# The first mixer for tile 0 alone ahead of the first gather, the search in quarters, tile 1's heads among the search's steps

## The chip, the core and the metric

The kernel runs on one core of a Trainium2 chip. A core has TensorE (PE), VectorE (DVE), ScalarE (ACT), GpSimd (POOL) and SyncE (SP), each with its own queue of instructions, and 16 DMA engines. Times are microseconds on the device, the lower the better.

## The reference

Two transformer blocks over 256 tokens of width 1024, all in float32. What matters here is the beginning, layer 0 of the first block:

```python
mix = mlstm_mixer(x, a_w_in, a_b_if, a_hn_g, a_w_out)     # 8 heads, causal over 256 tokens
x = layer_norm(DN_ALPHA * x + mix, ln_g[0, 0], ln_b[0, 0])
x = layer_norm(DN_ALPHA * x + peer_ffn(x, ...), ln_g[0, 1], ln_b[0, 1])
```

The mixer projects x to q, k (8 heads of 64), v (8 heads of 128), two gates a head and an output gate of 1024; per head it forms weights exp(...) under a causal mask, multiplies them with q k^T, sums over v, divides by a denominator, normalises each head, multiplies with the sigmoid of the output gate and projects by a_w_out.

`peer_ffn` finds 16 experts for each of 8 heads and each token: two lists of 128 scores (queries times sub-keys), the top 16 of each, the top 16 of their sums, and from these an index into a table of 16384 rows and a softmax gate. For each token it then takes 128 rows of u (1024 floats each), forms act = gelu(u . x), takes 128 rows of v and sums gate * act * v. The index depends on x behind the mixer.

## The kernel before

The 256 tokens are two tiles of 128 (tt = 0, 1), tokens on partitions. The experts' rows are gathered by GpSimd with one indirect DMA for each of the 128 picks of a tile (L924): 128 rows of 4 KB, 0.52 MB. There are eight passes, (layer, tile, u or v), of 128 gathers each, in one list, into 12 row slots (ROWS) in turn; a gather waits until the slot's last row was used (L912 to 936). For each pass GpSimd waits for `picks_ready`: once before the first 64 gathers of a u pass, once before the others. VectorE uses a u row by one product with a running sum (L969), a v row by one multiply-add (L973); in the passes 1, 3 and 5 TensorE takes every second run of four rows.

The code is cut into phases, at whose ends the engines meet (`end_phase`). VectorE's program is written by hand in order: `gather_begin(n)` opens a pass, `gather_some(k)` puts the next k rows of it at that place, so that a row stands in front of a wait.

Weights come through a ring of 3 slots of 2 MB. One list (`stream`) gives their order; SyncE walks it (L514 to 549), for each block waits until the slot's last content was read, and issues the load. The 23 loads of small parameters stand in front of block 3 (L527). In front of the block `keys0` it waits for BVEC and issues the bias rows' store to memory (L535), 1.5 MB. Results of TensorE go to 6 banks in turn (`job`); a bank has to be free again before its next job.

- Phase `mlstm` (L584): both tiles. TensorE forms q, k, v, then in a loop over 8 heads (L681) the weights' exponents `w`, q k^T `s`, and the sums over v `n`, with pieces of the output gate of both tiles between them; ScalarE takes exp, GpSimd masks (L864) and takes powers (L371), VectorE multiplies (L819) and normalises each head (L830 to 846). A transpose of the sub-keys follows (`pe_keys`, L564), then the transpose of tile 0's result.
- Phase `peer_route` for layer 0 (L1107): TensorE projects tile 0 by a_out, turns tile 1's result, projects half of it (`second_out(0)`, L1258), turns X of tile 0, and makes queries and scores of tile 0 in four groups of four lists; `second_out(1)` stands behind the second. VectorE normalises tile 0, then `picks(0)` (L1220) searches each group's lists for 16 values (`best8`, L1132), and after the second and the last group picks the pairs of half of the heads (`pick_half`, L1247; `best_pairs`, L1141), whose last instruction writes IDX (L1198). In front of the third group it normalises tile 1; behind it it begins pass 0. `step_done` puts a row in front of two waits in three. TensorE then makes tile 1's queries; their scores and search stand in the next phases, among the v rows.

Of the kernel before, what the change touches and what calls it, by code (L numbers as in the profile page):

```python
# [26 lines left out]
P = 128  # L27
# [70 lines left out]
def build(nc, a, consts, cwhere, scratch, out):  # L98
    ctx = ExitStack()
    with ctx:  # L100
# [91 lines left out]

        def enter(key, ap):
            place[key] = n = len(stream)
            stream.append(ap)
            slot_no.append(n % RING if not last_gather else (n - last_gather[0] + RING) % (RING + MORE))
            slot_use.append(slot_no[:n].count(slot_no[n]))
# [316 lines left out]
        def store_and_load(block):  # L514

            @block.sync
            def _(sp):
# [4 lines left out]
                for n, ap in enumerate(stream):  # L522
# [4 lines left out]
                    if n == RING:  # L527
# [18 lines left out]
                    elif n >= RING:  # L546
# [37 lines left out]
        def mlstm(block, st, KEYT):  # L584
            QT = sb("QT", [P, MH // 2, T], F32, st)
            KT = sb("KT", [P, MH // 2, T], F32, st)
            VA = sb("VA", [P, TT, MH, MV + 1], F32, st)
            OG = sb("OG", [P, TT, D], F32, st)
            GA = sb("GA", [MH, 8, T], F32, st)
            IG, GF, LN, CUM, GM, MM, NM, NMT = (GA[:, i, :] for i in range(8))  # L590
            ONE8 = sb("ONE8", [MH, T], F32, st)
            GTOK = sb("GTOK", [P, TT, 2 * MH], F32, st)
            GTS = sb("GTS", [P, TT, MH], F32, st)
            EMS = sb("EMS", [P, TT, MH], F32, st)
            DN = sb("DN", [P, MH, TT], F32, st)
            WT = [sb(f"WT{i}", [P, 384], F32, st) for i in range(2)]
            PT = [sb(f"PT{i}", [P, 384], F32, st) for i in range(2)]
            BST = sb("BST", [P, TT, 6], F32, st)
            MV2 = sb("MV2", [P, MH, TT, 2], F32, st)
            VR = sb("VR", [P, MH, TT], F32, st)  # L600
            NMR = sb("NMR", [P, MH, TT], F32, st)
            sel = con("sel", MH)
            GATE_PIECES = [((0, 1), (2, 3))] + [((2 * h + 2,), (2 * h + 3,)) for h in range(1, 7)] + [((), ())] * 2
            GATE_TAKEN = {1: ("og00",), 2: ("og01",), 4: ("og10",), 6: ("og11",)}

            @block.tensor
            def _(pe):
# [38 lines left out]
                def output_gate(pieces):  # L646

                    for x in pieces:
                        cb, tt, part = x // 8, x // 4 % 2, x % 4
                        name = f"og{cb}{tt}"  # L650
                        if x % 8 == 0:
                            pe.wait_ge(*landed(f"a_og{cb}"))
                        w = slot_of(f"a_og{cb}")
# [453 lines left out]
        def peer_route(block, st, l, tiles, tag, KEYT=None):  # L1107
# [253 lines left out]
            def _(dve):  # L1361
# [7 lines left out]
                if l == 1:  # L1369
                    dve_sums(beside)  # L1370
# [1370 lines left out]
```

## Time and profile before

| | us |
|---|---|
| median of 3 runs | 2295.28 (2287.59 to 2300.78) |
| profiled execution, its own time | 2298.92 |
| its span in the trace | 2297.2 |
| busy PE / DVE / ACT / POOL | 1539.9 / 1445.2 / 322.7 / 990.0 |
| gather queue: MB, share of 16 DMA engines | 536.94, 61.1% |
| the rest from SyncE's queue | 223.64, 27.5% |

The busy time is over the whole span; a matmul row "x16" counts 16 records, two for each product in float32. In the timelines a line gives the start in us from the span's beginning, the duration, and in brackets how long the engine was idle before and what ended that.

### The profile page before, as it was taken

The page shows a single profiled execution, that of the slowest core. Times are in us where ns is not written, and L with a number is a line of the kernel's source. Part 1 is how long each engine was busy: PE and PEld are TensorE (multiplying, and loading weights), DVE is VectorE, ACT ScalarE, POOL GpSimd, SP SyncE. Part 2 cuts the span into 40 slices and gives each one's busy share as a digit, 9 for nine tenths or more (in the row PEclk, how much of TensorE's full clock was granted, in tenths as well). Part 3 has the DMA queues.
Part 4 walks back from the last instruction along what each step waited for, and adds up shares of the span by engine and source line. Part 5 has one row for each costly group of instructions (what it writes and reads, how often), then busy time and mean ns, then how long its engine had stood idle before and what let it go on. Part 6 is the DMA issues. An engine that isn't in the chain of part 4 may idle for free. (4 is left out here: it accounts for less than half of the span.)

```text
span 2297.2 us, 17110 instructions
## 1 busy us (share of the span) xinstructions
PE 1539.9 (67%) x5266; PEld 889.4 (39%) x5266; DVE 1445.2 (63%) x3161; ACT 322.7 (14%) x777; POOL 990.0 (43%) x1059
## 2 busy tenths in 40 slices
PE   8987500477647458874672987656557656789997
PEld 6456500222225236321541553245333232465453
DVE  1236988678668854778688358867988666243101
ACT  1220100111112110110211111111320000123101
POOL 0102466666655555576465556643455442000000
PEclk9988755788876679886775998778568878798998
DMA  7436999999999999999999999999989999673671
GB/s 256 108 121 248 400 393 362 349 351 369 379 389 395 405 380 360 362 363 381 406 400 387 346 355 368 373 402 383 374 321 402 400 397 398 234 244 134 238 274 55
DMA packets 268532, 761.67 MB, mean 332 GB/s; under 512 B 21310, under 2 KB 46605, under 8 KB 267802
## 3 DMA queue, kind: packets, MB, share of 16 engines
q0 software_dynamic: 147456, 536.94, 61.1%
q1 hardware_dynamic: 120986, 223.64, 27.5%
q8 instruction: 43, 0.70, 0.1%
q14 instruction: 47, 0.39, 0.0%
HBM read 757.88 MB, written 2.62 MB: 331 GB/s over the span
## 5 line engine op out<-in xcount | busy, mean ns | idle before, releaser
L924 POOL DMA_INDIRECT ROWS<-in_peer_u,IDX x512 | 484.4, 946 | 458.9 <-DVE ROWS L969 268.2
L924 POOL DMA_INDIRECT ROWS<-in_peer_v,IDX x512 | 491.2, 959 | 363.3 <-PE bank L288 125.7
L969 DVE SCALAR_TENSOR_TENSOR ROWS<-ROWS,XP 128x1024 f32<-128x1024 f32 x512 | 598.4, 1216 | 20.4 <-issue 14.7
L973 DVE SCALAR_TENSOR_TENSOR XP<-ROWS,GATE,XP 128x1024 f32<-128x1024 f32 x316 | 406.1, 1285 | 168.1 <-DMA ROWS<-in_peer_v,IDX 149.1
L288 PE MATMUL bank<-ROWS,DG 128*128 128x512 f32 x774 | 383.4, 653 | 97.4 <-DMA ROWS<-in_peer_v,IDX 70.3
L288 PE MATMUL bank<-ring,XT 128*128 128x512 f32 (+6 forms) x928 | 401.5, 591 | 60.5 <-DMA ring<-in_ffn_w_up 30.1
L288 PEld LDWEIGHTS bank<-ring,XT 128*128 128x128 f32 x928 | 187.9, 212 | 254.1 <-issue 186.5
L288 PEld LDWEIGHTS bank<-ROWS,DG 128*128 128x128 f32 x774 | 158.8, 211 | 315.0 <-issue 210.4
L288 PE MATMUL bank<-XT,ring 128*128 128x128 f32 (+2 forms) x1504 | 212.4, 303 | 56.5 <-issue 29.0
L288 PEld LDWEIGHTS bank<-XT,ring 128*128 128x128 f32 (+1 forms) x1504 | 200.0, 206 | 73.3 <-issue 37.8
L371 POOL TENSOR_TENSOR stat<-stat,CN 128x1 f32<-128x1 f32 x6 | 3.3, 550 | 341.7 <-DVE stat L1827 136.7
L288 PE MATMUL bank<-KEYT,QP 128*128 128x128 f32 x128 | 23.1, 346 | 161.7 <-issue 158.8
L1009 ACT ACTIVATE DG<-CN,GATE 128x128 f32<-128x128 f32 x192 | 70.8, 398 | 341.6 <-PE bank L288 158.0
L303 PE MATMUL bank<-CN,X 128*128 128x128 f32 x128 | 27.1, 385 | 111.7 <-DVEq L450 95.9
L288 PE MATMUL bank<-ring,FT 128*128 128x512 f32 x132 | 66.8, 666 | 30.2 <-DMA ring<-in_ffn_w_down 22.5
L288 PEld LDWEIGHTS bank<-KEYT,QP 128*128 128x128 f32 x128 | 21.6, 256 | 163.7 <-issue 160.0
L288 PE MATMUL bank<-VEC,CN 13*128 13x512 f32 x84 | 52.0, 766 | 39.1 <-DVEq L450 30.7
L303 PEld LDWEIGHTS bank<-CN,X 128*128 128x128 f32 x128 | 22.9, 204 | 122.5 <-issue 122.5
L1135 DVE MAX8 TV<-bank 128x8 f32<-128x128 f32 x64 | 14.4, 285 | 85.8 <-PE bank L288 85.6
L573 PE MATMUL bank<-CN,ring 128*128 128x128 f32 x48 | 10.8, 409 | 84.9 <-issue 81.6
L288 PE MATMUL bank<-ROWS,XT 128*128 128x512 f32 (+3 forms) x160 | 58.6, 522 | 1.4 <-ACT XT L1804 1.4
L288 PEld LDWEIGHTS bank<-ring,FT 128*128 128x128 f32 x132 | 27.9, 216 | 67.8 <-issue 52.0
(385 smaller groups left out, 1455.7 us busy)
## 6 DMA issues: line engine op xcount, KB each, us to landing
ring<-in_peer_w_q SPq DMA_DIRECT2D x16, 2048.0 KB
ring<-in_ple_w_gate SPq DMA_DIRECT2D x10, 2048.0 KB
ring<-in_ffn_w_gate SPq DMA_DIRECT2D x8, 2048.0 KB
ring<-in_ffn_w_up SPq DMA_DIRECT2D x7, 2048.0 KB
ring<-in_a_w_in SPq DMA_DIRECT2D x6, 2048.0 KB
ring<-in_w_in SPq DMA_DIRECT2D x6, 2048.0 KB
ring<-in_ffn_w_down SPq DMA_DIRECT2D x6, 2048.0 KB
ROWS<-in_peer_u,IDX POOLq DMA_INDIRECT x512
```

Source lines behind the costliest of these rows:

```text
L288: return mm(out_, lhsT, rhs, start=start, stop=stop, skip_group_check=True)
L303: last = tr(b[:, j * P:(j + 1) * P], src[:, tt, (g + j) * P:(g + j + 1) * P], ident)
L371: G.tensor_tensor(cells, cells, CN[:, at:at + cells.shape[1]], ALU.pow).then_inc(*tick(name_out))
L573: last = tr(b[:, j * P:(j + 1) * P], w[:, 4 * g + j, :], ident)
L924: G.indirect_dma_start(ROWBUF[slot(n, c)][:, :], None, tables[table], bass.IndirectOffsetOnAxis(IDX[:, tt, c:c + 1], axis=0)).then_inc(row ...
L969: V.scalar_tensor_tensor(row, row, 1.0, XP[:, :], ALU.mult, ALU.mult, accum_out=ACTV[:, tt, c:c + 1]).then_inc(row_used, 1)
L973: V.scalar_tensor_tensor(XP[:, :], row, gate, XP[:, :], ALU.mult, ALU.add).then_inc(row_used, 1)
L1009: A.activation(DG[tensor_used(n, x) % DIAGS][:, :], ident, ACT.Copy, scale=GATE[:, tt, c:c + 1]).then_inc(diag_ready, 1)
L1135: V.max(vals[:, k, at:at + 8], source(k)).then_inc(*tick("dve_step"))
```

## The change

1. In phase `mlstm` the heads, the masks, the normalisation and the output gate are formed for tile 0 only: TensorE's products of 256 and 384 columns have 128, one output gate piece a head stands where two stood, and GpSimd's mask and powers are for one tile. q, k, v and the gates' exponents stay for both tiles; what tile 1 needs later is kept (`mlstm_kept`). Behind `pe_keys` TensorE forms the first half of tile 1's output gate, in `peer_route` behind a_out and the vectors the second half. The v tile's memory later holds tile 1's queries.
2. `second_heads` does tile 1's heads in `peer_route`, on TensorE and ScalarE behind tile 0's queries, the mask added by a matmul, and the division by the denominator folded into the normalisation behind all heads. VectorE's steps of it (`head_step`) stand among the last two groups' search steps and behind them; rows stand in front of nearly all of their waits. Then come a_out for tile 1, its norm, and its queries.
3. Pass 0's picks are made in four quarters (`pick_piece`), each behind its group's search. GpSimd waits for each quarter; pass 0 begins behind the second one (before: behind the third search).
4. The first 14 weight blocks get slots from a table of 6, the three upper ones in ROWS; GpSimd's gathers 0, 4 and 8 wait until the query weights there were read. The small parameters' loads move behind `a_v1`.

```diff
+        early_slot = {"a_gate": 0, "a_q": 1, "a_k": 2, "a_v0": 3, "a_v1": 4, "a_og0": 5, "a_og1": 0, "keys0": 4, "a_out0": 1,
+                      "a_out1": 2, "peer_q0_0": 3, "peer_q0_1": 5, "peer_q0_2": 4, "peer_q0_3": 5}
...
-                    if n == RING:
+                    if n == 5:
                         for o, i in vectors:
...
@@ mlstm, TensorE, loop over the heads @@
-                        mul(b[:, 0:T], sh, NM, True, True).then_inc(bank_ready(f"w{h}"), 1)
-                        output_gate(GATE_PIECES[i][0])
+                        mul(b[:, 0:P], sel[:, h * P:(h + 1) * P], NM[:, 0:P], True, True).then_inc(bank_ready(f"w{h}"), 1)
+                        if i % 4 == 0:
+                            pe.wait_ge(*landed(f"a_og{i // 4}"))
+                        output_gate_part(0, i // 4, i % 4)
...
                 pe_keys(PE, "0")
+                for part in range(4):
+                    output_gate_part(1, 0, part)
                 pe_turn(PE, "yt", Y, "y_ready", tiles=(0,))
...
@@ second_heads @@
+            def head_step(i):
+                if i < MH:
+                    h = i
+                    V.wait_ge(bank_ready(f"s{h}"), turn(f"s{h}"))
+                    V.wait_ge(bank_free(f"w{h}"), turn(f"w{h}"))
+                    if h >= 2:
+                        V.wait_ge(bank_ready(f"n{h - 2}"), turn(f"n{h - 2}"))
+                    V.scalar_tensor_tensor(PT[h % 2][:, :], result(f"s{h}")[:, 0:T], MQK ** -0.5, WT[h % 2][:, :], ALU.mult, ALU.mult).then_inc(bank_free(f"s{h}"), 1)
+                if i >= 1:
+                    h = i - 1
+                    V.wait_ge(bank_free(f"n{h}"), turn(f"n{h}"))
+                    V.bn_stats(BST[:, h % 2, :], y1(h)).then_inc(*tick("dve_step"))
+                    gather_some(1)
+                    V.wait_ge(*now("dve_step"))
+                    V.bn_aggr(MV1[:, h, :], BST[:, h % 2, :]).then_inc(*tick("dve_step"))
+            def on_vector(first):
+                for i in range(first, MH + 1):
+                    gather_some(2)
+                    head_step(i)
...
@@ issue_gathers @@
-                        if table == "u" and c == PICKS // 2:
-                            pool.wait_ge(picks_ready, 2 * (TT * l + tt) + 2)
+                        if table == "u" and c % (PICKS // pieces_of(n)) == 0:
+                            pool.wait_ge(picks_ready, picked(n) + c // (PICKS // pieces_of(n)) + 1)
+                        if n == 0 and c in (0, 4, 8):
+                            pool.wait_ge(*released[place[("peer_q0_0", "peer_q0_2", "peer_q0_3")[c // 4]]])
...
@@ picks, for each group g @@
-                    if g == 2 and early:
-                        pick_half(tt, 0)
-                        dve_residual_half(1, 1)
-                        dve_first_norm(1)
...
                     best8(score, TV, TI, 0, lists)
+                    if early and g == 2:
+                        second_head_step(0)
...
+                    if early and g == 3:
+                        second_head_step(2)
+                    best8(lambda k: SC[:, k % 4, :], TV, TI, 8, lists)
+                    if early and g >= 2:
+                        second_head_step(2 * g - 3)
+                    if early:
+                        pick_piece(tt, g, (lambda: second_head_step(4)) if g == 3 else None)
+                    if early and g == 1:
                         V.wait_ge(*nth("x_copied", 2))
                         gather_begin(0)
...
@@ peer_route, TensorE @@
-                    pe_turn(PE, "yt", Y, None, tiles=(1,))
...
-                    second_out(0)
+                    for part in range(4):
+                        output_gate_part(1, 1, part)
...
                 for tt in tiles[1:]:
+                    second_on_tensor()
+                    pe.wait_ge(*nth("second_ready", 1))
+                    pe_turn(PE, "yt", Y, None, tiles=(1,))
...
+                    for cb in range(2):
+                        pe_rows(PE, slot_of(f"a_out{cb}"), f"o{cb}1", XT, 1, 0, 512)
+                        weight_read(f"a_out{cb}", f"o{cb}1")
...
@@ peer_route, VectorE @@
                 picks(tiles[0])
+                if l == 0:
+                    second_on_vector(5)
+                    gather_some(8)
+                    dve_residual_half(1, 0)
+                    gather_some(4)
+                    dve_residual_half(1, 1)
+                    dve_first_norm(1)
+                    gather_some(max(0, rows_left() - 10))
```

## Rows read from the trace of the kernel before

**Rows 1.** Busy us (x instructions) of PE PEld DVE ACT POOL, PEclk, DMA share, GB/s

```profile
0.00:206.00 206.00, 187.97 (x715) 117.92 (x716) 65.81 (x247) 37.07 (x71) 10.11 (x28) 0.92 0.51 159
206.00:409.00 203.00, 49.73 (x374) 47.83 (x372) 175.01 (x384) 8.00 (x13) 122.50 (x129) 0.62 1.01 387
409.00:1930.00 1521.00, 982.61 (x3049) 546.71 (x3049) 1111.31 (x2269) 210.42 (x521) 853.09 (x896) 0.78 0.99 377
```

**Rows 2.** Timeline of GpSimd: start, us, engine, line, what, [idle before <- releaser]

```profile
206.75 1.15 POOL L924 DMA_INDIRECT ROWS<-in_peer_u,IDX  x1 [77.18 <-DVE IDX L1198]
...
408.71 0.94 POOL L924 DMA_INDIRECT ROWS<-in_peer_v,IDX  x1 [0.30 <-issue]
```

**Rows 3.** Timeline of TensorE, a piece of the output gate in two heads' steps

```profile
89.04 1.98 PE L288 MATMUL bank<-ring,XT 128*128 128x512 f32 x4
...
95.10 1.98 PE L288 MATMUL bank<-ring,XT 128*128 128x512 f32 x4
```

**Rows 4.** Timeline of SyncE's DMA queue

```profile
77.72 7.61 SPq L549 DMA_DIRECT2D ring<-in_peer_sub_keys  x1
```

**Rows 5.** Busy time by stretch, around the bias store and the sub-keys

```profile
86.00:91.00 5.00, 5.00 (x17) 2.35 (x17) 2.50 (x11) 0.73 (x2) 0.72 (x3) 1.00 0.86 156
91.00:108.00 17.00, 16.96 (x59) 9.19 (x59) 7.22 (x33) 4.95 (x13) 3.01 (x7) 1.00 0.45 51
108.00:112.00 4.00, 4.00 (x14) 2.02 (x13) 1.28 (x7) 0.72 (x2) 1.24 (x3) 1.00 0.79 229
```

**Rows 6.** Timeline of TensorE, from the value products to the first queries

```profile
45.17 27.63 PE L288 MATMUL bank<-ring,XT 128*128 128x512 f32 x64
...
124.25 1.78 PE L573 MATMUL bank<-CN,ring 128*128 128x128 f32 x8
...
131.87 1.97 PE L303 MATMUL bank<-CN,Y 128*128 128x128 f32 x8 [0.84 <-DVE Y L851]
135.59 15.87 PE L288 MATMUL bank<-ring,XT 128*128 128x512 f32 x32 [1.76 <-PEq L450]
...
155.89 8.83 PE L288 MATMUL bank<-ring,XT 128*128 128x512 f32 x16
164.56 1.04 PE L303 MATMUL bank<-CN,X 128*128 128x128 f32 x8
```

**Rows 7.** Timeline of VectorE, first search and first half of tile 0

```profile
175.76 0.89 DVE L1135 MAX8 TV<-bank 128x8 f32<-128x128 f32 x4 [10.21 <-PE bank L288]
...
180.85 0.28 DVE L1138 FIND_INDEX8 TI<-TV,SC 128x8 uint32<-128x128 f32 x1
...
190.42 0.23 DVE L1250 CAST TF<-TI 128x128 f32<-128x128 uint32 x1
...
198.45 1.23 DVE L1188 TENSOR_TENSOR QP<-HALFF,CN 128x1024 f32<-128x1024 f32 x1
...
206.26 0.20 DVE L1198 TENSOR_SCALAR IDX<-EX 128x64 int32<-128x64 f32 x1
```

**Rows 8.** Timeline of VectorE, last search and second half, with rows between

```profile
229.91 0.89 DVE L1135 MAX8 TV<-bank 128x8 f32<-128x128 f32 x4 [4.32 <-PE bank L288]
...
239.36 0.22 DVE L1250 CAST TF<-TI 128x128 f32<-128x128 uint32 x1
...
267.36 0.20 DVE L1198 TENSOR_SCALAR IDX<-EX 128x64 int32<-128x64 f32 x1
```

**Rows 9.** Timeline of VectorE, rows of the u pass back to back

```profile
282.07 1.22 DVE L969 SCALAR_TENSOR_TENSOR ROWS<-ROWS,XP 128x1024 f32<-128x1024 f32 x1
...
283.21 1.22 DVE L969 SCALAR_TENSOR_TENSOR ROWS<-ROWS,XP 128x1024 f32<-128x1024 f32 x1
```

**Rows 10.** Timeline of VectorE, a head's step of the first mixer

```profile
89.76 0.49 DVE L841 BATCH_NORM_STATS2 BST<-Y 128x6 f32<-128x128 f32 x2
...
91.91 0.56 DVE L819 SCALAR_TENSOR_TENSOR PT<-bank,WT 128x384 f32<-128x384 f32 x1 [1.18 <-PE bank L288]
```

**Rows 11.** Busy time by stretch, rows of the u pass alone

```profile
274.00:310.00 36.00, 0.00 (x0) 0.00 (x0) 36.00 (x65) 0.00 (x0) 27.25 (x29) 0.50 1.03 407
```

More of the change, by code:

```diff
@@ new lines, in output_gate_part @@
+        def output_gate_part(tt, cb, part):
+            name, w = f"og{cb}{tt}", slot_of(f"a_og{cb}")
+            if part == 0:
+                job(name, hold=True)
+                if turn(name) > 1:
+                    PE.wait_ge(bank_free(name), turn(name) - 1)
+            for k in range(2 * part, 2 * part + 2):
+                last = mul(result(name)[:, :], XT[:, k, tt * P:(tt + 1) * P], w[:, k, :], k == 0, k == KD - 1)
+            if part == 3:
+                held.discard(jobs[name][0])
+                last.then_inc(bank_ready(name), 1)
+                if tt == 1:
+                    weight_read(f"a_og{cb}", name)
@@ L594, in mlstm @@
[L594 to L601, printed above, removed]
+            DN = sb("DN", [P, MH], F32, st)
+            BST = sb("BST", [P, 6], F32, st)
@@ L644, in _ @@
                     weight_read(f"a_v{cb}", f"v{cb}1")
[L646 to L653, printed above, removed]
-                        if part == 0:
-                            job(name)
-                            if turn(name) > 1:
-                                PE.wait_ge(bank_free(name), turn(name) - 1)
-                        for k in range(2 * part, 2 * part + 2):
-                            last = mul(result(name)[:, :], XT[:, k, tt * P:(tt + 1) * P], w[:, k, :], k == 0, k == KD - 1)
-                        if part == 3:
-                            last.then_inc(bank_ready(name), 1)
-                        if x % 8 == 7:
-                            weight_read(f"a_og{cb}", name)
                 pe.wait_ge(S("first_in"), 32)
@@ L745, in normalise @@
                     A.wait_ge(*nth("head_stats", h + 1))
-                    for tt in range(TT):
-                        y = Y[:, tt, h * MV:(h + 1) * MV]
-                        A.activation(y, y, ACT.Identity, scale=VR[:, h, tt:tt + 1], bias=NMR[:, h, tt:tt + 1]).then_inc(*tick("head_normed"))
+                    y = Y[:, 0, h * MV:(h + 1) * MV]
+                    A.activation(y, y, ACT.Identity, scale=VR[:, h:h + 1], bias=NMR[:, h:h + 1]).then_inc(*tick("head_normed"))
                 for h in range(MH):
+                    if h == 4:
+                        A.wait_ge(bank_ready("og00"), turn("og00"))
+                        copy(A, OG0[:, 0:512], result("og00")[:, :]).then_inc(bank_free("og00"), 1)
                     A.wait_ge(bank_ready(f"w{h}"), turn(f"w{h}"))
@@ L768, in _ @@
                 act_keys(KEYT)
+                A.wait_ge(bank_ready("og01"), turn("og01"))
+                copy(A, OG1[:, 0:512], result("og01")[:, :]).then_inc(bank_free("og01"), 1)
                 take_turn(A, "yt", XT, [(0, 0)])
@@ L1139, in best8, with best_pairs @@
                 step_done()
-            def best_pairs(tt, half):
-                HH = PH // 2
+            def best_pairs(tt, half, between=None):
+                n = 2 * (TT * l + tt)
+                HH = PH // pieces_of(n)
                 NP = HH * TOPK
@@ L2690, in peers @@
                 phase(peer_done, 1)
+            kept_mem.close()
             keys_mem.close()
```

312 lines of the change are left out of this document (202 added, 110 removed).

## The prediction

> **What bounds the kernel now.** I read the busy times by stage first [rows 1]. From 206 to 1930 us the 16 DMA engines are busy 0.99 to 1.01 of the time at 377 to 387 GB/s, while VectorE has room (175 of 203 us, then 1111 of 1521). This is the stream of 1024 expert rows of 0.52 MB each. Ahead of it lie 206 us with the DMA at 0.51. Next I read GpSimd's timeline [rows 2]: the first gather is issued at 206.75 after 77 us of waiting for VectorE's IDX, and the first v gather at 408.71. Everything behind the first v gather is unchanged in the code and bound by the same stream, so I ask one question: by how much does 408.71 move? The kernel's time should move by the same amount.
>
> **The path to the first gather.** The change strips tile 1 off it. Per head TensorE now spends 6.06 us (89.04 to 95.10 [rows 3]); of it one of two output gate pieces (1.98 us each) goes, and the products of 256 and 384 columns shrink to 128, so about 2.9 us stay. Eight heads: 74 to 98 us instead of 74 to 124. If nothing else were late, 25 us would be gained here. Something is late: the sub-keys. TensorE meets `pe_keys` ahead of everything that follows, and waits for their landing. SyncE issues them at 77.72 [rows 4], right behind the 1.5 MB store of bias rows. From 91 to 108 the DMA sits at 0.45 busy and 51 GB/s [rows 5]; the burst at 86 to 91 (156 GB/s less the steady 51, so 0.5 MB of the 1.05 MB of sub-keys) is all they get, and only from 108 does the rate rise, to 229. I read it so: the store holds about half of the engines until 108, and the sub-keys' share on those engines lands behind it, at about 110. Before, nothing showed that: `pe_keys` ran at 124.25 [rows 6]. The change leaves the store, its place in SyncE's queue and the sub-keys' place behind it alone, so the wait that is late next ends at 110.
> The page "DMA: Bandwidth & Descriptors" of the Trainium skill ("Why a DMA increments its semaphore by 16 and not by 1") says that a transfer is spread over the largest number up to 16 that divides its slowest dimension, 8 for these 8 heads of bias, and that only the full 16 means that all has landed. By it the wait stands; the 0.45 busy share agrees.
>
> From 110 on, by rows 6: the sub-keys' transposes 3.6 us (8 records take 1.78), to 113.6. Then the first half of tile 1's output gate, 16 records, by a_out's 32 in 15.87: 7.9, to 121.5. From the turn of tile 0 to a_out's start, 131.87 to 135.59, 3.7: to 125.2. a_out for tile 0: 15.9, to 141.1 (151.5 before). From there to the turn of X it was 13.1 us (to 164.56), and TensorE's own work fills it: vectors, 8.83 for 16 records of `second_out(0)`, a turn like that of 1.04. The second output gate half has as many records as `second_out(0)`, and the turn goes: 12.1, to 153.2. These groups ran partly at the lower clock (0.50 and 0.55 us a record, against 0.43 in the 64 records of 27.63), which costs up to 4 us in all; I take half of that off: 151. The first search begins 11.2 later, as now (175.76 [rows 7]), at 162.2, and takes 5.4 (to 181.1).
> The search's half takes 16.0 alone (190.42 to 206.46). A quarter halves six wide operations of 1.23 (7.4 to 3.7) and some 5 us of list searches; the small ones stay: 9.9 us. Four quarters thus cost VectorE 7.6 us more than two halves. First gather: 162.2 + 5.4 + 9.9, with the issue 178, 29 us earlier.
>
> **From the first gather to the first v gather.** The 12 row slots can be filled (waits for peer_q0_2 and peer_q0_3 hold slots 4 to 11 until queries 2 and 3 are done, by the same distances about 180 and 189), but VectorE takes no row until the second quarter is through: 178 + 5.4 + 9.9 = 193. Then VectorE is what is slow, up to tile 1's output projection (`o01` ready). Its work there, apart from rows:
> Two searches at 4.9: 229.91 to 239.36 is 9.45, with four rows of 1.14 inside [rows 8, 9]. Two quarters at 8.4: the half took 28.2 with twelve rows inside, so 14.5 without, less 3.7 and 2.4. Eight head steps at 0.75: PT of 256 elements about 0.35 (384 take 0.56), one bn_stats and one aggregate at 0.4 together, half of a pair and its follower [rows 10]. Normalising 4.7: some 12 small operations at 0.2, and 2048 elements at 1.2 per 1024. Sum 9.8 + 16.8 + 6.0 + 4.7 = 37.3.
> Rows written into this stretch by the code: a search and a quarter have 23 steps, two in three with a row, twice: 30.7; 10 more around them; `second_on_vector` 25; with the first 8 in front of the residual 73.7. At 1.14 (282.07 to 283.21 [rows 9]): 84. Waits left: the third head step finds its score bank only just freed (2 us), and behind the 9 rows in front of `o01` (10.3) stand a turn, its copies and a projection half, about 12 (2 us). So `o01` is ready at 193 + 37.3 + 84 + 4 = 318.
> From there the weights come back. a_out holds two ring slots until then, so three blocks of peer_q01 (2.1 MB each) and gate, projection and gate of the embedding (5.2 MB) load beside the remaining 42 gathers (22.2 MB, and 3 in flight, 1.6): 35.3 MB, less some 6 gathers under way when v is first issued (3.1), 32.2 MB at 387 GB/s: 83 us. First v gather at 401.5 against 408.7: 7 us earlier. VectorE alone would need about 73 us from `o01` to the last row, which the DMA covers, so its late stalls cost nothing; without that cover they would count in full.
> Bounds for what the trace doesn't show: a head step costs between nothing (it fills a wait) and 2.4 us (all of the old chain up to its end by rows 3's spacing less the gate pieces), so -6 to +13. The 83 us are 79 at the 407 GB/s of the best stretch [rows 11] and 85 at 377. The clock gives -2 to +2. A wait left over in front of `o01`: 0 to 25, see D. Edits without a price: `a_v0` and `a_v1` pass the 23 small parameter loads, which are first waited for behind the value products (at 72.8), and the DMA has half of that stretch free; `peer_q0_1` now waits for the gate's weights (121) and is wanted at 160; GpSimd's part shrinks to one tile under TensorE's 2.9 us a head.
>
> **How it stands to the times.** The profiled execution took 2298.9 (span 2297.2), the median is 2295.3; 7.2 off the median is 2288. Under 0.5% (11.5 us) can't be told from no change here.
>
> **Rivals.**
> B, the sub-keys are there in time (0.18). For it: half of them land by 91. Against: the flat 51 GB/s behind that. Then the heads end at 99, VectorE's last products (some 5 us) free the banks of the last two groups of sub-keys, and the gate's half ends at 112 instead of 121.5: all moves 9 earlier, 2279.
> C, the DMA is full from the first gather on (0.12). The 12 slots and the rows in front of every wait speak for it; that 12 slots are only 15 us of cover speaks against. 64 MB of rows beyond those in flight and 11.5 MB of weights at 387 are 195 us, from 178 to 373: 36 earlier, 2259.
> D, slower (0.18): VectorE waits for TensorE in tile 1's heads. A head has 7 products in 14 records of 0.13 (the 1.04 for 8), 1.8 us, 3.6 at the half clock; a handover with copy costs 1.8 (3.7 less the turn's 1.97), so 5.4 in a row. VectorE's step with three rows lasts 4.2. If TensorE doesn't run ahead by one head, nine steps wait 1.2 each, and the two projections at 0.86 a record instead of 0.43 wait 6.9 each: 25 us. It decides from 7 us on; in full it makes 2313. For it: TensorE has 0.50 granted where it idles beside rows [rows 11]. Against: with six banks in turn, a head's w and s come before the last head's PT is needed.
> The page "TensorE: Matmul & The Clock Gate" of the Trainium skill ("Part 1") has the throttled state as the default, released by activity; short bursts among rows might by it stay at 1.2 GHz, which is D's condition. For idle stretches the trace agrees; none before the first v gather shows such bursts.
>
> **Chances and range.** The forecast (A) has 0.52, with its own range 2280 to 2297. Faster by over 11.5 us: B 0.14, C 0.12, A's edge 0.11, together 0.37. Slower: D 0.13, A 0.04, together 0.17. Within: 0.46. Eight in ten: from near C, 2265, to short of D's full price, 2307.
>
> **What would show it.** The sub-keys' transposes start at 108 to 112, with TensorE idle since about 99 (B: at 99). First gather at 174 to 182. Between it and `o01` (near 318, some 74 rows done) the DMA at 0.8 to 0.9 and GpSimd waiting for VectorE's rows. Then DMA at 1.0 up to the first v gather at 395 to 408. Head steps on VectorE closer than 4.5 us kill D. From the first v gather on, the same distances as before. I am wrong if it comes before 390 or after 412, or if it moves and the end doesn't.

## The result and the profile after

The changed kernel takes 2305.56 us in the median (33 runs, 2298.65 to 2315.87), the kernel before 2297.36 us beside it (33 runs): 1.0039 of it, 95% interval 1.0028 to 1.0049, so 9 us slower. The forecast was 7 us faster. The profiled execution took 2303.52 us, its span 2301.8.

First the busy times by stage, as in [rows 1]. Columns: stretch, its length, then busy us (and instructions) of TensorE, its weight loads, VectorE, ScalarE, GpSimd, then TensorE's granted clock, the DMA engines' busy share, and GB/s.

```profile
193.50:325.40 131.90, 53.85 (x155) 36.18 (x156) 122.88 (x333) 18.83 (x49) 75.72 (x78) 0.53 0.88 309
325.40:388.96 63.56, 25.88 (x106) 19.28 (x105) 58.05 (x103) 1.40 (x3) 39.46 (x42) 0.63 1.03 402
409.00:1930.00 1521.00, 994.79 (x3096) 555.28 (x3096) 1114.31 (x2280) 214.31 (x526) 844.37 (x892) 0.78 0.99 376
1930.00:2302.00 372.00, 321.01 (x1133) 176.82 (x1131) 96.62 (x265) 67.36 (x172) 6.21 (x9) 0.90 0.60 211
```

From the end of tile 0's search (193.5) to the first v gather everything reads as a success, and behind 409 us the DMA runs as before (0.99 of the time, 376 GB/s). So the loss shows between 389 us and the first rows of v. GpSimd's timeline shows it (columns: start, duration, engine, line, operation, and in brackets the idle time before it and what ended it); it answers to [rows 2]:

```profile
180.26 1.15 POOL L1042 DMA_INDIRECT ROWS<-in_peer_u,IDX  x1 [72.48 <-DVE IDX L1330]
...
346.57 0.94 POOL L1042 DMA_INDIRECT ROWS<-in_peer_u,IDX  x1 [0.30 <-issue]
...
383.68 0.94 POOL L1042 DMA_INDIRECT ROWS<-in_peer_u,IDX  x1 [1.87 <-DVE ROWS L1095]
...
388.96 0.94 POOL L1042 DMA_INDIRECT ROWS<-in_peer_v,IDX  x1 [0.30 <-issue]
390.21 0.94 POOL L1042 DMA_INDIRECT ROWS<-in_peer_v,IDX  x1 [0.30 <-issue]
418.34 0.94 POOL L1042 DMA_INDIRECT ROWS<-in_peer_v,IDX  x1 [27.19 <-DVE ROWS L1095]
```

The first v gather comes at 388.96, 20 us earlier than before (408.71). The third comes at 418.34, 7 us later than before (411.21): between the two GpSimd waits 27 us for VectorE to give a row slot free. VectorE and ScalarE in that stretch:

```profile
385.51 0.08 DVE L1095 DVE_READ_ACCUMULATOR ROWS<-ROWS,XP 128x1 f32 x1 [0.87 <-issue]
416.64 0.29 DVE L1181 TENSOR_REDUCE SUM<-GATE 128x8 f32<-128x128 f32 x1 [31.05 <-ACT GATE L1171]
```
```profile
393.47 0.60 ACT L326 ACTIVATE VA<-bank 128x512 f32<-128x512 f32 x1 [47.38 <-remote]
400.10 0.60 ACT L326 ACTIVATE VA<-bank 128x512 f32<-128x512 f32 x1 [6.03 <-PE bank L296]
...
414.39 0.60 ACT L326 ACTIVATE VA<-bank 128x512 f32<-128x512 f32 x1 [6.55 <-PE bank L296]
```

VectorE is idle for 31 us at the first instruction of the next phase (L1181), because the softmax exponent it needs stands in ScalarE's order behind the four copies of tile 1's query blocks, and these come at 393 to 414. The chain goes back to TensorE, which makes the blocks (L296):

```profile
346.19 10.27 PE L296 MATMUL bank<-XT,ring 128*128 128x128 f32 x64 [0.73 <-issue]
357.40 0.36 PE L296 MATMUL bank<-XT,ring 128*128 128x128 f32 x1 [0.94 <-issue]
...
364.49 0.37 PE L296 MATMUL bank<-XT,ring 128*128 128x128 f32 x1 [1.75 <-issue]
366.60 0.37 PE L296 MATMUL bank<-XT,ring 128*128 128x128 f32 x1 [1.73 <-issue]
...
392.63 0.37 PE L296 MATMUL bank<-XT,ring 128*128 128x128 f32 x1 [0.35 <-issue]
393.34 21.02 PE L296 MATMUL bank<-XT,ring 128*128 128x128 f32 x172 [0.33 <-issue]
```

The first block's 64 records take 10.27 us and end at 356.5. Then 20 records stand alone or in pairs, from 357 to 393, each behind up to 2.4 us of idle time that ends in nothing the profile shows ("issue"); from one start to the next it is 0.7, 1.4, 2.1 or 2.8 us. Then the other 172 run in one stretch. The first block's copy comes 37 us after the block's end: its signal is late too. From 345 to 379 GpSimd issues a gather every 1.245 us (0.94 busy, 0.30 idle), and TensorE comes free 2 us after the last gather of the stretch (390.21 to 391.2). The three gathers before the last three stand up to 2.8 us apart (380.87, 383.68, 386.47), and TensorE stays held beside them. And SyncE, which hands a ring slot to the next weights when a query block is done, puts out the third transfer of its group (x3, which lasts 68 us) only at the end of this, at 393.5, and the embedding's weights at 400 to 414:

```profile
325.42 68.42 SPq L557 DMA_DIRECT2D ring<-in_peer_w_q  x3
400.09 0.37 SPq L557 DMA_DIRECT2D ring<-in_ple_w_gate  x1
...
414.39 0.37 SPq L557 DMA_DIRECT2D ring<-in_ple_w_gate  x1
```

So two things are to be explained: what holds TensorE, and why before it wasn't held.

### The profile page after: what moved, and what is told of

It is laid out like the page before. It is cut to its first block and busy times, and to the rows that moved or that the text cites. A ratio compares the mean times of both kernels' runs of the same rounds, so it can differ in the third digit from the quotient of the medians.

```text
span 2301.8 us, 17361 instructions
## 1 busy us (share of the span) xinstructions
PE 1580.7 (69%) x5334; PEld 917.0 (40%) x5334; DVE 1448.9 (63%) x3218; ACT 334.1 (15%) x808; POOL 982.4 (43%) x1051
## 5 line engine op out<-in xcount | busy, mean ns | idle before, releaser
L1042 POOL DMA_INDIRECT ROWS<-in_peer_v,IDX x512 | 485.9, 949 | 393.8 <-PE bank L296 124.5
L296 PE MATMUL bank<-ROWS,DG 128*128 128x512 f32 x774 | 388.9, 661 | 94.6 <-DMA ROWS<-in_peer_v,IDX 68.1
L296 PE MATMUL bank<-ring,XT 128*128 128x512 f32 (+6 forms) x832 | 356.6, 588 | 65.7 <-DMA ring<-in_ffn_w_up 32.4
L296 PEld LDWEIGHTS bank<-ROWS,DG 128*128 128x128 f32 x774 | 160.2, 213 | 316.2 <-issue 212.8
L296 PEld LDWEIGHTS bank<-ring,XT 128*128 128x128 f32 x832 | 170.6, 216 | 237.8 <-issue 171.9
L296 PE MATMUL bank<-XT,ring 128*128 128x128 f32 (+2 forms) x1248 | 187.5, 310 | 66.6 <-issue 50.7
L296 PEld LDWEIGHTS bank<-XT,ring 128*128 128x128 f32 (+1 forms) x1248 | 174.3, 210 | 83.0 <-issue 61.6
L296 PE MATMUL bank<-ROWS,XT 128*128 128x512 f32 (+3 forms) x256 | 102.3, 554 | 1.4 <-ACT XT L1953 1.4
L296 PE MATMUL bank<-ring,FT 128*128 128x512 f32 x132 | 66.4, 663 | 29.5 <-DMA ring<-in_ffn_w_down 21.2
L296 PE MATMUL bank<-VEC,CN 13*128 13x512 f32 x88 | 56.2, 785 | 37.8 <-DVEq L458 32.8
L296 PEld LDWEIGHTS bank<-ROWS,XT 128*128 128x128 f32 x256 | 47.1, 195 | 50.7 <-issue 47.9
L296 PEld LDWEIGHTS bank<-ring,FT 128*128 128x128 f32 x132 | 27.8, 215 | 66.7 <-issue 52.4
L2792 DVE SCALAR_TENSOR_TENSOR SGF<-bank,stat,SGF 128x512 f32<-128x512 f32 (+1 forms) x12 | 8.4, 704 | 69.8 <-PE bank L296 69.8
```

The costliest lines, as they stand in the source:

```text
L296: return mm(out_, lhsT, rhs, start=start, stop=stop, skip_group_check=True)
L1042: G.indirect_dma_start(ROWBUF[slot(n, c)][:, :], None, tables[table], bass.IndirectOffsetOnAxis(IDX[:, tt, c:c + 1], axis=0)).then_inc(row ...
L2792: V.scalar_tensor_tensor(g, result(f"u{e}{tt}")[:, 0:wide[e]], rms_cells(tt)[0], g, ALU.mult, ALU.mult).then_inc(*tick("gated"))
```

## The experiments

Theory 1: back-to-back gathers of GpSimd hold TensorE's instructions and signals up (a signal is the semaphore increment by which an engine tells the others that a step is done). Theory 2: the queries wait for something of their own (weights, a bank, the clock), or for DMA bandwidth. All ratios are to the kernel before, run on the same chip beside each kernel; the level of both drifts by some 10 us from chip to chip, so kernels are compared by these ratios and not by their microseconds. A run without an interval is a single execution; its time is given beside the median of the kernel before, whose own executions lie up to 8 us to either side of it.

**e1_hold: no gathers while the queries run.**
```
+                        if n == 0 and c == 96:
+                            pool.wait_ge(bank_ready("q31"), turn("q31"))
                         issue(n, c)
```


> The changed kernel, in which GpSimd issues no gather of u behind number 95 of tile 0 until tile 1's last queries (q31) are ready. Theory 1 (while gathers are issued back to back, every 1.25 us, TensorE is fed its instructions too slowly, and tile 1's query blocks e1 to e3 in 128-column products come as single records between 357 and 393 us): with the gathers held, from about 352 us, each of the three blocks takes 7 to 10 us, q31 is ready at 370 to 385 instead of 414, and the held 32 gathers start then, so the first v gather comes 20 to 30 us later than 389 and the kernel ends 5 to 20 us later than the changed one. Theory 2 (the queries wait for something that the gathers have no part in: a block of weights, a bank, VectorE or ScalarE): singles between 357 and 393 stay, q31 is ready at about 414 as before, the gathers start only then and the kernel is some 40 us slower.

One execution: 2303.67 us, against 2286.89 before (1.0073). TensorE's timeline:
```profile
345.76 30.35 PE L296 MATMUL bank<-XT,ring 128*128 128x128 f32 x256 [0.73 <-issue]
```
All 256 records in one stretch of 30 us, done at 376. The single records are gone, with the same weights, banks and products. GpSimd stood still for 33 us (its next gather waited 33.34 us, to 376.87), and the kernel is no faster than the changed one: 33 us without a gather cost at least what the hold-up costs (third v gather 419.10 against 418.34). Theory 1 is right in that the gathers do it.

**e2_wide: a quarter of the instructions.**
```
-                        queries(slot_of(f"peer_q{l}{tt}_{e}"), tt, e)
+                        pe_rows(PE, slot_of(f"peer_q{l}{tt}_{e}"), f"q{e}{tt}", XT, tt, 0, 512)
```


> The changed kernel, in which tile 1's queries are made of 8 products of 512 columns a block instead of 32 of 128 columns: as many columns, a quarter of the instructions. (The outcome is transposed, so tile 1's picks and rows are other ones; as many of them.) Theory 1 (instructions reach TensorE too slowly under the back-to-back gathers): a quarter of the instructions need a quarter of the supply, so the four blocks take 7 (clock 2.4 GHz) to 14 us (1.2 GHz) each from 346 us, the last is ready at 374 to 402 instead of 414, the third v gather comes at 392 to 405 instead of 418, and the kernel is 10 to 25 us faster than the changed one (0.990 to 0.996 of it; 0.994 to 1.000 of the kernel before). Theory 2 (TensorE's data, its banks, or a wait of the queries for weights): the blocks are as late as now, 414, and the time stays at 1.004 of the kernel before.

Ratio 0.9975 (0.9960 to 0.9991).
```profile
347.49 23.10 PE L296 MATMUL bank<-ring,XT 128*128 128x512 f32 x48 [0.73 <-issue]
376.76 10.10 PE L296 MATMUL bank<-ring,XT 128*128 128x512 f32 x16 [6.17 <-issue]
```
Three blocks in 23 us and the last at 387, inside the expected 374 to 402. It is 15 us faster than the changed kernel. The columns and bytes are the same, and the number of instructions is a quarter. The kernel leaves out the turning of the outcome, so tile 1 gathers other rows, as many of them; f1_turn below puts the turn back. Signals are late here too: the second block is done at about 363, and its copy comes at 374.69.

**e3_bias: the late sub-keys.**
```
-                    if n == place["keys0"]:
+                    if n == place["peer_q0_2"]:
```


> The changed kernel, in which the 1.5 MB store of bias rows stands in SyncE's queue behind the sub-keys and in front of the third query block, instead of ahead of the sub-keys. If the wait of TensorE for the sub-keys (11.34 us, to 114.5) is their place behind that store: the sub-keys are there before TensorE is done with the heads (103), the wait goes, and the first gather comes 9 to 11 us earlier, at 169 to 171 instead of 180. The end follows only if tile 1's queries do too: if they are as late as the gathers' start makes them (the same distance), 9 us faster (1.000 of the kernel before); if what ends the phase is TensorE's supply under the gathers at full rate, the gathers run at full rate 9 us earlier as well and the gain is between 0 and 9 us, 1.000 to 1.004. If the wait has another cause, the first gather stays at 180.

Ratio 0.9996 (0.9980 to 1.0011): 10 us better than the changed kernel. The sub-key transposes of the changed kernel, those of e3_bias, and the first gather of e3_bias:
```profile
114.46 3.67 PE L581 MATMUL bank<-CN,ROWS 128*128 128x128 f32 x16 [11.34 <-DMA ROWS<-in_peer_sub_keys]
```
```profile
102.96 1.91 PE L581 MATMUL bank<-CN,ROWS 128*128 128x128 f32 x8
```
```profile
172.69 1.15 POOL L1042 DMA_INDIRECT ROWS<-in_peer_u,IDX  x1 [65.09 <-DVE IDX L1330]
```
The wait was their place behind the store. Of the 11.5 us gained at 103, 7.6 reach the first gather (172.7 against 180.3; expected were 9 to 11), since the second 8 records of these transposes now wait 3.58 us for VectorE. The single records are still there, 347 to 383, as early as the gathers at full rate are, and VectorE waits 33 us instead of 31.

**e6_half and e8_busy: bandwidth, issuing, or a busy GpSimd?** e6_half gathers half rows (2 KB) for tile 0's u rows at the same pace; e8_busy puts 40 small operations on GpSimd in the place of the gathers.
```
-                G.indirect_dma_start(ROWBUF[slot(n, c)][:, :], None, tables[table],
+                w, rows = (D // 2, a["peer_u"].rearrange("l e (h d) -> (l e h) d", h=2)) if n == 0 else (D, tables[table])
+                G.indirect_dma_start(ROWBUF[slot(n, c)][:, 0:w], None, rows,
```


> The changed kernel, in which the gathers of tile 0's u rows bring rows of half the length (2 KB of other experts; tile 0's products with them are then other numbers). VectorE's work is as long, so GpSimd still issues a gather every 1.25 to 1.3 us where only rows are used, but the DMA is half as busy there. Theory A (GpSimd's issuing, back to back, is what holds TensorE): single records with idle time of 1 to 2.4 us stay in tile 1's queries, and the last block is ready 60 to 70 us behind their start. Theory B (the row packets that fill the DMA are): the 256 records run in one stretch of 22 to 31 us, and the last block is ready at about 375.


```
+                        if n == 0 and c == 96:
+                            pool.wait_ge(bank_ready("xt11"), turn("xt11"))
+                            for _ in range(40):
+                                pool_op()
+                            pool.wait_ge(bank_ready("q31"), turn("q31"))
```


> The changed kernel, in which GpSimd, from the moment the second half of tile 1's turned X is ready (about 345 us) and ahead of gather 96, does 40 small power operations of 0.55 us one after the other and then waits for tile 1's last query block, as in e1_hold: GpSimd busy, but no gather issued. If only the issue of gathers holds TensorE up: the 256 records come in one stretch of about 30 us as in e1_hold, done at 376. If any work of GpSimd does: single records with idle time of 1 to 2.4 us until the 40 operations are through (370 to 380), the last block at 390 to 400.

One execution each: 2300.99 us against 2296.49 before (1.0020), and 2302.95 against 2288.29 (1.0064). The busy times from 357 to 376 us in the changed kernel, then in e6_half, then a piece of TensorE's timeline in e6_half:
```profile
357.00:376.00 19.00, 3.23 (x9) 2.67 (x10) 18.46 (x33) 0.00 (x0) 14.43 (x16) 0.55 1.03 408
```
```profile
357.00:376.00 19.00, 3.26 (x9) 2.53 (x9) 19.00 (x33) 0.00 (x0) 14.43 (x16) 0.50 0.72 209
```
```profile
373.75 0.37 PE L296 MATMUL bank<-XT,ring 128*128 128x128 f32 x1 [2.43 <-issue]
376.55 0.37 PE L296 MATMUL bank<-XT,ring 128*128 128x128 f32 x1 [2.43 <-issue]
```
Half the bytes (209 GB/s against 408), the same 16 gathers, the same 9 records of TensorE in 19 us: bandwidth isn't it. Packets fell as well, from 5188 to 2687 between 345 and 390 us; what stayed is a gather of 128 rows every 1.25 us. Nor does each late record wait for instructions to be loaded: the two instruction queues of the changed kernel moved one packet each in these 45 us. In e8_busy GpSimd works without a pause and issues nothing; its timeline, and TensorE's:
```profile
346.22 25.00 POOL L1051 TENSOR_TENSOR WT<-CN 128x1 f32<-128x1 f32 x40 [1.65 <-PE bank L311]
```
```profile
346.80 31.15 PE L296 MATMUL bank<-XT,ring 128*128 128x128 f32 x256 [0.73 <-issue]
```
TensorE runs through. So it takes gathers, one upon the other, and a busy GpSimd isn't enough.

**e4_narrow and e5_wide: the same in the kernel before.** There tile 1's queries stood elsewhere, and beside the stretch of pure rows (274 to 408) TensorE had nothing to do. Six blocks of products of which no use is made are put there, each waiting for its own signal (e4_narrow is shown; e5_wide has 8 products of 512 columns in the place of the 32).
```
+                    for x in range(6):
+                        b = job(f"dummy{x}")
...
+                        for k in range(32):
+                            last = mul(b[:, 0:128], XT[:, k % KD, 0:P], XT[:, k % KD, P:T], k == 0, k == 31)
+                        last.then_inc(bank_ready(f"dummy{x}"), 1)
+                        PE.wait_ge(bank_ready(f"dummy{x}"), turn(f"dummy{x}"))
```


> The kernel before, with 6 added blocks of 32 products of 128 columns on TensorE (64 records each, no use is made of them) once tile 1's queries are done, at about 270, beside the stretch up to 408 in which VectorE takes only rows and GpSimd issues at full rate. If the hold-up belongs to this neighbourhood and not to the changed kernel's code: each block takes 20 to 60 us instead of 7 to 10 with single records and idle time of 1 to 2.4 us, they are not done before the gathers of tile 0's u rows end (about 405), and the kernel is 5 to 30 us slower. If the changed code is needed for it (its banks, slots or waits): six blocks in 45 to 60 us, done by 335, and the same time as before.

> The kernel before with 6 added blocks as in e4_narrow, but each of 8 products of 512 columns (16 records, as many columns; no use is made of them). By the number of instructions: a block takes 7 to 14 us without single records. But each block waits for its own signal as in e4_narrow, where that wait took up to 44 us: if signals are late whatever the form of the products, the six blocks still end behind the gathers of tile 0's u rows (about 430), and the kernel is about as late as e4_narrow (2322); if signals are late only behind many instructions, they are done by 370 and the time is within 5 us of the kernel before.

e4_narrow took 2321.98 us, against a median of 2296.49 before (25 us slower); e5_wide 2287.42, against 2288.29. e4_narrow, TensorE and then GpSimd:
```profile
268.11 9.04 PE L288 MATMUL bank<-XT 128*128 128x128 f32 x64 [2.32 <-DVEq L450]
...
294.09 0.27 PE L288 MATMUL bank<-XT 128*128 128x128 f32 x1 [2.53 <-issue]
...
385.58 10.06 PE L288 MATMUL bank<-XT 128*128 128x128 f32 x64 [44.31 <-issue]
433.19 17.00 PE L288 MATMUL bank<-XT 128*128 128x128 f32 x122 [37.56 <-remote]
```
```profile
385.70 0.94 POOL L924 DMA_INDIRECT ROWS<-in_peer_u,IDX  x1 [0.46 <-DVE ROWS L969]
389.26 0.95 POOL L924 DMA_INDIRECT ROWS<-in_peer_u,IDX  x1 [2.62 <-DVE ROWS L969]
...
426.62 0.94 POOL L924 DMA_INDIRECT ROWS<-in_peer_v,IDX  x1 [0.30 <-issue]
```
and e5_wide:
```profile
284.24 7.10 PE L288 MATMUL bank<-X,XT 128*128 128x512 f32 x16
310.84 9.50 PE L288 MATMUL bank<-X,XT 128*128 128x512 f32 x16 [19.50 <-remote]
333.31 8.51 PE L288 MATMUL bank<-X,XT 128*128 128x512 f32 x16 [12.97 <-remote]
352.36 9.23 PE L288 MATMUL bank<-X,XT 128*128 128x512 f32 x16 [10.53 <-remote]
```
The changed code isn't needed for it. In narrow form the second block is taken apart into single records, the third starts 44 us after the last of them, and the fourth starts only at 433, 6.6 us after the last gather of that run. By the code, what a block waits for is its own predecessor's signal. In wide form no block is taken apart, but behind the third, fourth and fifth the signals are 10 to 20 us late, and that fits beside the rows. Neither expectation on e5_wide was quite right: the blocks are fast (all six are done by 362) and the signals late. Between 353 and 386 GpSimd's gathers in e4_narrow were mostly 1.43 us apart, not 1.245, and the signal stayed out up to 385.6, when GpSimd was still issuing at that spacing (a pause follows, 386.6 to 389.3). The wait had begun under gathers at 1.245, so this doesn't show that 1.43 alone would bring it about.

**f2_hold, f1_turn: two repairs.** Both have e3_bias's edit.
```
+                        if n == 0 and c == 100:
+                            pool.wait_ge(bank_ready("q11"), turn("q11"))
```


> The changed kernel with the store of the bias rows behind the sub-keys, and GpSimd holds gather 100 of tile 0's u rows until the second of tile 1's query blocks (q11) is ready. If the late queries and the full rate of the gathers keep each other up (queries that don't end hold the ring slots, so no weights come to share the DMA, so the gathers go on at full rate), a hold of some 10 us breaks this: behind it the weights load beside the gathers (a gather every 2 us), the last block is ready at about 370 to 380, and the time is 0.993 to 0.998 of the kernel before in spite of the hold. If the gathers alone decide, e2 and e3 come as single records again once GpSimd goes on, the last block is at 395 to 410, and the time is 0.999 to 1.004.

Ratio 0.9973 (0.9956 to 0.9990), 5 us better than e3_bias, though the intervals overlap. GpSimd is back at 1.24 us from 353.6 on. 206 records run by 362; then they come one to four at a time until 395.9, 5 us after GpSimd's last gather. The trace is that of "the gathers alone decide", with the last block ready at 402; the time is better than that expectation had it (0.999 to 1.004). A short hold loosens the knot and doesn't keep it loose.

```
+                        pe_rows(PE, slot_of(f"peer_q{l}{tt}_{e}"), f"q{e}{tt}", XT, tt, 0, 512)
...
+            def turn_queries(e):
...
+                for j in range(4):
+                    last = tr(b[:, j * P:(j + 1) * P], rows_of(e)[:, j * P:(j + 1) * P], ident)
```


> The changed kernel with both repairs. Tile 1's queries are made of 8 products of 512 columns a block (token rows, 16 records), copied to the space of the output gate, turned with 4 transposes a block and copied to their place; the same numbers come out as in the changed kernel. And the store of the bias rows stands behind the sub-keys. If the cause of the late queries is the number of instructions of TensorE under back-to-back gathers: first gather at 169 to 171, the last query block ready 30 to 45 us behind the turn of X (370 to 385 instead of 414), no gap of VectorE over 5 us there, and the time is the 9.8 us of the moved store and most of the 14.7 us of the wide products under the changed kernel: 0.990 to 0.996 of the kernel before. If the transposes and their copies are themselves held up by the gathers, the last block is as late as now and the time is 0.998 to 1.002.

Ratio 0.9939 (0.9915 to 0.9962): 14 us faster than the kernel before, 23 than the changed one. Here too a signal is late: the second block ends at 354.5 and its copy comes at
```profile
369.99 0.60 ACT L326 ACTIVATE OG<-bank 128x512 f32<-128x512 f32 x1 [21.59 <-remote]
```
and VectorE still waits 8 us at the phase's end, now with the DMA full (1.03 between 383 and 391).

**e7_pace, f3_pace, p1_pace: gathers further apart.** One operation of 0.55 us on one column ahead of each gather from 96 on: of the changed kernel alone (p1_pace), with e3_bias's edit (e7_pace), and in f1_turn for gathers 96 to 111 (f3_pace).
```
+                        if n == 0 and c >= 96:
+                            pool_op()
```


> The changed kernel with the store of the bias rows behind the sub-keys, and a small power operation of GpSimd (0.55 us) ahead of each of gathers 96 to 127 of tile 0's u rows: 1.9 us from one to the next, GpSimd about as busy as before (0.8 of the time), the queries in their 128-column form. If it is the rate of issue that holds TensorE up: the 256 records come in one stretch of 22 to 31 us, the last block is ready at 365 to 375, and the time is 0.993 to 0.998 of the kernel before. If a busy GpSimd is enough: single records stay, the last block is at 400 or later, and the time is 1.000 to 1.008.

> The kernel of run f1_turn, in which GpSimd also does one small power operation (0.55 us) ahead of each of gathers 96 to 111 of tile 0's u rows, so that they are issued some 1.9 us apart instead of 1.25. If the signals of TensorE come late only while gathers are issued back to back: the copy of the second query block comes within 1 us of its end (it was 15 us late in f1_turn), the four blocks are turned 10 to 15 us earlier, their ring slots take weights in the place of the gathers that are held back, and the time is 0.992 to 0.995 of the kernel before, like f1_turn's 0.9939. If what the pace costs is more than what the earlier blocks give, 0.995 to 0.999.

> The changed kernel with one edit: the small power operation of GpSimd (0.55 us) ahead of each of gathers 96 to 127 of tile 0's u rows, the store of the bias rows left ahead of the sub-keys. If the lateness of tile 1's queries is the whole of what the change lost, this edit alone brings back what the predicted chain gave: first gather at 180 as in the changed kernel, the last query block ready at 375 to 385 instead of 414, no idle time of VectorE over 5 us at the end of the phase, and, with e7_pace at 0.9946 and the moved store worth 0.0043 of it, 0.996 to 1.001 of the kernel before, nearest 0.9989. If the two edits don't add up, and the moved store is what makes the pace work, it stays at 1.002 to 1.004.

Ratios 0.9946 (0.9927 to 0.9966) for e7_pace, 0.9923 (0.9894 to 0.9951) for f3_pace and 0.9986 (0.9969 to 1.0003) for p1_pace, all three as expected. e7_pace, the timelines of TensorE, GpSimd and VectorE, and the busy times from 345 to 375:
```profile
335.23 23.75 PE L296 MATMUL bank<-XT,ring 128*128 128x128 f32 x192 [0.73 <-issue]
364.04 8.76 PE L296 MATMUL bank<-XT,ring 128*128 128x128 f32 x64 [5.06 <-DMA ring<-in_peer_w_q]
```
```profile
355.08 0.99 POOL L1042 DMA_INDIRECT ROWS<-in_peer_u,IDX  x1 [0.29 <-POOL WT L1051]
356.10 0.59 POOL L1051 TENSOR_TENSOR WT<-CN 128x1 f32<-128x1 f32 x1
356.97 0.99 POOL L1042 DMA_INDIRECT ROWS<-in_peer_u,IDX  x1 [0.29 <-POOL WT L1051]
```
```profile
388.58 0.29 DVE L1193 TENSOR_REDUCE SUM<-GATE 128x8 f32<-128x128 f32 x1 [0.62 <-ACT GATE L1183]
```
```profile
345.00:375.00 30.00, 22.74 (x190) 22.36 (x188) 20.38 (x35) 2.11 (x4) 23.86 (x31) 0.94 1.03 397
```
With gathers 1.88 us apart the narrow queries run as if alone, VectorE's 31 us at the phase's end are 0.6, and the DMA is as full as ever (1.03, 397 GB/s), because finished queries let the weights in between the rows. Slower gathers lost nothing.

The times of the gathers in the profiled executions beside the ratios:
```
            first u   first v   third v   ratio
before      206.75    408.71    411.21    1
changed     180.26    388.96    418.34    1.0039
p1_pace     178.53    404.05    406.54    0.9986
e3_bias     172.69    378.98    409.75    0.9996
e7_pace     170.72    395.45    397.93    0.9946
f1_turn     173.11    382.21    393.11    0.9939
f3_pace     171.55    387.35    391.44    0.9923
```
The third v gather puts the seven in the order of their ratios; the first v gather doesn't. The pace alone moves it from 418.34 to 406.54, 11.8 us, and the ratio by 0.0053, 12 us: what the change lost between its two ends is this hold-up. With it gone (p1_pace) the change is worth about 3 us; the forecast said 7, and the interval holds both. Of the runs not in the table f2_hold fits the order (406.11 and 0.9973), and the single executions with a third v gather at 415 to 421 (e6_half, e1_hold, e8_busy) are at the slow end; e2_wide, whose tile 1 gathers other rows, doesn't fit (396.67 and 0.9975). Fastest is f3_pace, 18 us under the kernel before, though its interval overlaps those of f1_turn and e7_pace, and e7_pace is the simplest of the three.

## Why the prediction was wrong

By its own steps:

**The path to the first gather: right.** Sub-keys late behind the store: forecast end of the wait 110, measured 114.5 with TensorE idle for 11.3 us, and e3_bias showed it to be the store. The rule cited beside it (the Trainium skill, "DMA: Bandwidth & Descriptors", "Why a DMA increments its semaphore by 16 and not by 1") agrees with this wait; how many engines the store used no run here shows. Rival B is out. First gather 178 forecast, 180.26 measured: heads at 3.16 us instead of 2.9, and the earlier terms about as said.

**From the first gather to `o01`: nearly right.** DMA 0.88, as forecast (0.8 to 0.9). `o01` is taken at 325.4 instead of 318; 4.8 us in front of it is a wait that ends in nothing on the core's engines:
```profile
325.43 0.69 DVE L1404 SCALAR_TENSOR_TENSOR Y<-X,bank 128x512 f32<-128x512 f32 x1 [4.82 <-remote]
```
TensorE's 16 records for `o01` end by 323, and GpSimd had issued back to back from 311.7 to 321.7, so this looks like a first late signal; no run tests it. Rival C (DMA full at once) is out. So is D as it was told: the half clock that it assumed did come (0.53 granted in this stretch), but in tile 1's heads VectorE waits for TensorE once, 2.1 us.

**From `o01` to the first v gather, 83 us: wrong, and the first sign.** It took 63.6 us. The sum put three blocks of queries and 5.2 MB for the embedding into it. The last query block and the embedding's weights, 7.3 MB or 18 us at 402 GB/s, didn't load there, since their slots were not free. They had to be loaded later. The prediction itself said that a first v gather before 390 would prove it wrong, and it came at 389.

**"VectorE's late stalls cost nothing, the DMA covers": the step that failed.** It counted VectorE's work from `o01` (some 73 us, measured 60) and asked nothing of TensorE's. What it put at nothing was a stall of 31 us at L1181, which made the third v gather 7 us later than before instead of earlier. The queries of tile 1 moved from a stretch with weights beside them, where gathers are 2 us apart, into the stretch of pure rows, where they are 1.245 apart. Before, they took 21.68 us for 192 records; there, 68 us for 256. With 12 slots of rows and 31 us of waiting, the cover was gone after the second v gather. It may also keep itself going: held queries keep their slots, so no weights come between the rows, so the gathers go on at full rate. The runs don't show that loop to be needed; in f2_hold a block was done in time and the single records came back.

**"From the first v gather on the same distances": wrong as put, right one step on.** From the third v gather to the end they are the same within 3 us (1886.0 before, 1883.5 after, in the two spans). The measure was one that two free slots could fool.

That the time fell inside the stated range (2265 to 2307) is luck: it did so by the edge left for D, with the sign of D and another mechanism. TensorE was late, but in the queries and not in the heads, and not by its clock.

The sign was in the trace of before, unread: TensorE's last query block of tile 0 beside the first twelve gathers, and tile 1's beside slower ones.
```profile
211.96 5.37 PE L288 MATMUL bank<-XT,ring 128*128 128x128 f32 x46 [0.84 <-issue]
218.95 0.27 PE L288 MATMUL bank<-XT,ring 128*128 128x128 f32 x1 [1.62 <-issue]
...
221.10 0.36 PE L288 MATMUL bank<-XT,ring 128*128 128x128 f32 x1 [1.16 <-issue]
...
232.32 21.68 PE L288 MATMUL bank<-XT,ring 128*128 128x128 f32 x192 [0.73 <-issue]
```
Four single records, 5 us in all, between 219 and 224, where GpSimd issued from 206.75 to 220.66 every 1.245 us; then 192 in one piece. "issue" in front of single records of a product that needs nothing new is the line to stop at.

## What to carry to other kernels

When work moves to another stretch, ask for each engine's share of it what that stretch's neighbours do to it, not only how long it takes: here TensorE's part was free in one place and took twice as long and more in the other. In this kernel it paid to issue the gathers no faster than their rows were needed while TensorE had many small instructions to run (12 us), and to give the moved block few large ones (15 us). And measure the gain at a point that the buffers can't reach ahead of, here the third gather and not the first.

## What the runs showed of the hardware

- Gathers issued by GpSimd 1.245 us apart for some 10 us hold TensorE up: the first single record came 12 us after they had become back to back in the changed kernel, 9 us in f2_hold. From then on its instructions come one at a time, one in 0.7 to 2.8 us (9 in 19 us; once 3.5 us in f2_hold), and its signals up to 44 us late (e4_narrow). They came free 2 us (changed kernel) and 5 us (f2_hold) after the last gather.
- Queries that began beside gathers 1.88 us apart (e7_pace, p1_pace) or about 2 us apart (before, 232 to 254) were not held. Such a spacing doesn't free at once what is already held: in the changed kernel single records went on beside gathers 1.9 to 2.8 us apart (379 to 386). Where between 1.245 and 1.88 us it begins was not measured.
- It doesn't hang on the bytes (209 GB/s or 408), nor is a busy GpSimd enough (40 operations in 25 us without effect).
- Products of 512 columns nearly run through under it (e2_wide: 48 records in 23.1 us; in f1_turn two of 64 stood alone), but their signals are late as well (some 12 us in e2_wide, 10 to 20 in e5_wide, 15 in f1_turn).
- By which path it happens stays open. The Trainium skill ("DMA: Bandwidth & Descriptors", "SWDGE vs HWDGE vs iDMA") says that GpSimd itself writes the descriptors of its transfers into rings in SBUF. No run here shows whether it is these writes that stand in the way, or what the gathers do once they are issued. e6_half and e8_busy fit the first: half rows left GpSimd's 0.94 us for a gather as they were, and without gathers there was no effect. No run changed the number of rows of a gather.
